# A hybrid decoder layer: the output gates' projection cut into pieces between the steps of the recurrence

**Profile.** The page is one execution under the profiler, slowest core; times in us unless marked ns, Lnnn a source line. Parts: engine busy times, 40 slices in busy tenths (PEclk is TensorE's granted clock), DMA queues, the critical chain, the costliest instruction groups (busy, mean ns, idle before and its releaser), DMA issues.

```text
span 1430.9 us, 21849 instructions
## 1 busy us (share of the span) xinstructions
PE 1396.1 (98%) x9390; PEld 1320.7 (92%) x9390; DVE 628.6 (44%) x963; ACT 360.8 (25%) x520; POOL 111.3 (8%) x123
## 2 busy tenths in 40 slices
PE   7999998999999998999999999999999999999997
PEld 7999996899999996899898989898989898989896
DVE  5322359465322368554424242424242424242427
ACT  5221545422222445642111111111111111111114
POOL 0000355100000166000000000000000000000000
PEclk9999999799999999999999999999999999999999
DMA  5621201234221310221010101010101010101003
GB/s 179 177 88 62 89 31 60 89 111 156 89 88 62 111 37 31 71 104 60 30 60 29 59 30 59 29 59 29 59 29 59 29 59 29 59 29 59 29 1 125
DMA packets 28114, 94.54 MB, mean 66 GB/s; under 512 B 2176, under 2 KB 15648, under 8 KB 19232
## 3 DMA queue, kind: packets, MB, share of 16 engines
q1 hardware_dynamic: 28064, 93.81, 18.7%
HBM read 85.81 MB, written 8.00 MB: 66 GB/s over the span
## 4 chain that ended last, share of the span: by engine, by line
PE 59%; DVE 1%; ACT 1%; issue 0%; DVEq 0%
PE ps L1520 19%; PE ps L1521 19%; PE ps L1522 19%; PE ps L1527 1%; PE ps L1528 1%; PE ps L1558 1%; DVE x_res L1467 0%; PE ps L1708 0%; DVE x_res L1476 0%; PE ps L1762 0%; PE ps L1786 0%; PE ps L1791 0%; DVE b_main L1293 0%; DVE pr_main L1079 0%; ACT pr_main L707 0%
## 5 line engine op out<-in xcount | busy, mean ns | idle before, releaser
L1520 PE MATMUL ps<-f_hi,whi 128*128 128x384 f32 (+1 forms) x1056 | 347.9, 329 | 0.6 <-DVE f_lo L1055 0.6
L1521 PE MATMUL ps<-f_lo,whi 128*128 128x384 f32 (+1 forms) x1056 | 347.7, 329 | 0.0
L1522 PE MATMUL ps<-f_hi,wlo 128*128 128x384 f32 (+1 forms) x1056 | 347.6, 329 | 0.0
L1445 DVE TENSOR_TENSOR gated<-gated,ps 128x384 f32<-128x384 f32 (+1 forms) x66 | 35.1, 532 | 402.7 <-ACT gated L941 402.7
L941 ACT ACTIVATE gated<-ps 128x384 f32<-128x384 f32 (+1 forms) x66 | 31.3, 474 | 667.9 <-PE ps L1522 667.8
L1520 PEld LDWEIGHTS ps<-f_hi,whi 128*128 128x128 f32 x1056 | 198.4, 188 | 1.1 <-issue 0.7
L1521 PEld LDWEIGHTS ps<-f_lo,whi 128*128 128x128 f32 x1056 | 198.4, 188 | 0.5
L1522 PEld LDWEIGHTS ps<-f_hi,wlo 128*128 128x128 f32 x1056 | 198.4, 188 | 0.0
L1520 PE MATMUL ps<-h_hi,whi 128*128 128x256 f32 (+1 forms) x624 | 180.2, 289 | 0.5 <-DVE h_lo L1055 0.4
L1522 PE MATMUL ps<-h_hi,wlo 128*128 128x256 f32 (+1 forms) x624 | 179.7, 288 | 0.0
L1521 PE MATMUL ps<-h_lo,whi 128*128 128x256 f32 (+1 forms) x624 | 179.7, 288 | 0.0
(11 more groups left out here) (270 smaller groups left out, 2033.7 us busy)
## 6 DMA issues: line engine op xcount, KB each, us to landing
raw<-in_wstream_f SPq DMA_DIRECT2D x33, 1024.0 KB, 4.8
raw<-in_wstream_a SPq DMA_DIRECT2D x19, 1024.0 KB, 4.8
raw<-in_wstream_b SPq DMA_DIRECT2D x16, 1024.0 KB, 4.8
x_res<-in_x_prompt SPq DMA_DIRECT2D x12, 512.0 KB, 5.9
out_y_prompt<-x_res SPq DMA_DIRECT2D x7, 512.0 KB, 2.6
x_res<-in_state_hgrn SPq DMA_DIRECT2D x4, 512.0 KB, 8.8
val<-in_x_prompt SPq DMA_DIRECT2D x4, 512.0 KB, 5.7
out_new_hgrn_s<-x_res SPq DMA_DIRECT2D x4, 512.0 KB, 4.7
```

The costliest lines, as they stand in the source:

```text
L1445: nc.vector.tensor_tensor(gated[:, s, 0:w], gated[:, s, 0:w], ps[:, 2 * s + 1, 0:w], ALU.mult).then_inc(gm_done, 1)
L1520: nc.tensor.matmul(out, a_hi, b_hi, start=first, stop=False)
L1521: nc.tensor.matmul(out, a_hi, b_lo, start=False, stop=False)
L1522: return nc.tensor.matmul(out, a_lo, b_hi, start=False, stop=last)
```

**Timings so far.**

| | before |
|---|---|
| median of 3 runs | 1435.81 us (1434.93 to 1437.65) |
| profiled execution, its own time | 1433.11 us |
| its span in the trace | 1430.9 us |
| PE busy | 1396.1 us (98%) |
| DVE busy | 628.6 us (44%) |
| ACT busy | 360.8 us (25%) |
| POOL busy | 111.3 us (8%) |
| granted PE clock, mean | 0.988 |

**Computes.**

```python
h = rmsnorm(x); p = h @ w_in
# group A (4 heads, keys of 64) and group B (4 heads, keys of 128); values and gates 128 wide per head
q_in, k_in = q * exp(b), k * exp(-b)              # b: cumulated log decay inside a chunk of 32
att = where(causal, q_in @ k_in.T, 0)
o = q_in @ S + att @ v
S = exp(b_last) * S + (k * exp(b_last - b)).T @ v
o = o * rsqrt(mean(o * o) + eps) * onorm * silu(gate)
x = x + o @ w_o
x = x + (silu(h2 @ w1) * (h2 @ w3)) @ w2          # h2 = rmsnorm(x), hidden width 2816
```

**Change tried.**

- The four units of output gates leave the ten of the projection and become units of their own (G units) behind the values. They are cut into pieces of 24 matmuls (one tile of 128 features, one pass over columns): 16 pieces in the first half, 8 in the second. `G_PIECES[h][c]` says how many pieces stand at each of four places in step `c`: before the transposed keys, before the scores, before the state products, and before the sums of squares.
- In the second half all feature-major projections take 512 columns in one pass in place of two passes of 256.
- The scores, the outputs and the sums of squares of a step now share banks 0 and 1, the transposed keys and the state products share banks 2 and 3; the gates use 4 to 7. The sums of squares of a step follow its own outputs, not the next step's state products.
- The decayed queries and keys overwrite their sources or stand in a work area inside `x_res`, with one buffer per half in place of two that take turns; a few waits come earlier for that (`d_of` below waits for the scores of the step before).
- The gates' silu was two ACT passes (Silu) and a POOL multiply by the gain. Now ACT computes the sigmoid of each tile as exp, ln(1 + .), exp, in the same table set as the recurrence, and DVE multiplies by the gain and the product in PSUM. The gating of the outputs moves from POOL to DVE (`gate_o`).
- The first tiles of the output projection (`o_tile`) begin inside and right behind the last step.

```diff
+A_UNITS, V_UNITS, G_UNITS, O_UNITS = 6, 4, 4, 4
 L_UNIT = A_UNITS
 L_SIZE = KT_D * RANK2
 V0_UNIT = L_UNIT + 1
-O0_UNIT = V0_UNIT + V_UNITS
+G0_UNIT = V0_UNIT + V_UNITS
+O0_UNIT = G0_UNIT + G_UNITS
 HALF_UNITS = O0_UNIT + O_UNITS
 F0_UNIT = 2 * HALF_UNITS
-A_TILES = 2 * A_UNITS
+A_TILES = 2 * (A_UNITS + G_UNITS)
...
+G_COLS = [[(0, 256), (256, 256 + NS)], [(0, HALF)]]
+G_PIECES = [[(1, 2, 1, 1), (0, 2, 1, 2), (0, 2, 1, 2), (0, 1, 0, 0)],
+            [(1, 1, 0, 1), (0, 1, 0, 1), (0, 1, 0, 1), (0, 1, 0, 0)]]
+def g_pieces(h, c, at):
+    done = sum(sum(G_PIECES[h][m]) for m in range(c)) + sum(G_PIECES[h][c][:at])
+    return range(done, done + G_PIECES[h][c][at])
+def g_piece(h, n):
+    q = n % len(G_COLS[h])
+    g, ft = divmod(n // len(G_COLS[h]), 2)
+    return g, ft, q
+def g_bank(h, g, ft, q):
+    return 4 + 2 * ft + q if h == 0 else (6, 4)[g % 2] + ft
+def o_bank(h, r):
+    return (4, 0)[r % 2] if h == 0 else (4, 6)[r % 2]
...
+            def gate_tiles(h, c, at):
+                last_q = len(G_COLS[h]) - 1
+                for n in g_pieces(h, c, at):
+                    g, ft, q = g_piece(h, n)
+                    if q < last_q:
...
+                    if ft == 0:
+                        act.wait_ge(gp_pe, G_UNITS * h + g + 1)
+                    else:
+                        act.wait_ge(used, u + 1)
+                    bank = g_bank(h, g, ft, 0)
+                    src = (ps[:, bank:bank + 2, 0:256].rearrange("p q (c t) -> p q c t", c=2) if h == 0
+                           else ps[:, bank, :].rearrange("p (q c t) -> p q c t", q=2, c=2))
+                    tile = p_main[:, :, GT + 2 * g + ft, :].rearrange("p (q c) t -> p q c t", q=2)
+                    nc.scalar.activation(tile, src, ACT.Exp, scale=-1.0).then_inc(ge_act, 1)
+                    act.wait_ge(ge_act, m)
+                    nc.scalar.activation(tile, tile, ACT.Ln, bias=ones[:, 0:1]).then_inc(gn_act, 1)
+                    act.wait_ge(gn_act, m)
+                    nc.scalar.activation(tile, tile, ACT.Exp, scale=-1.0).then_inc(gs_act, 1)
+                    if ft == 1:
+                        split_hi(u + 2)
...
+                    else:
+                        src = ps[:, b0, :].rearrange("p (c o t) -> p c o t", c=NSC, o=1)
+                        last = nc.scalar.activation(p_main[:, :, bass.ds(tile, 1), :], src, ACT.Copy)
...
             def d_of(C):
-                c, j = C % NSC, C % 2
-                if c == 0:
-                    dve.wait_ge(h_lo_used, C // NSC + 1)
-                else:
-                    dve.wait_ge(used, HALF_UNITS * (C // NSC) + O0_UNIT)
+                c, h = C % NSC, C // NSC
+                if c == 0 and h == 1:
+                    dve.wait_ge(out_st, 16 * NH)
                 dve.wait_ge(b_done, C + 1)
-                if C >= 2:
-                    dve.wait_ge(att_pe, 2 * (C - 1))
-                    dve.wait_ge(pool_k, C - 1)
+                if C >= 1:
+                    dve.wait_ge(att_pe, 2 * C)
+                    dve.wait_ge(pool_k, C)
                 b = b_main[:, c].rearrange("p s (c t) -> p (s c) t", t=CH)
-                nc.vector.tensor_tensor(k_out[j][:].rearrange("p s (c t) -> p (s c) t", t=CH),
+                nc.vector.tensor_tensor(k_out[h].rearrange("p s (c t) -> p (s c) t", t=CH),
                                         b[:, :, CH - 1:CH].broadcast_to((P, SLOTS * NCH, CH)), b,
                                         ALU.subtract).then_inc(d_done, 1)
...
+            def gate_tiles(h, c, at):
...
+                    src = (ps[:, bank:bank + 2, 0:256].rearrange("p q (c t) -> p q c t", c=2) if h == 0
+                           else ps[:, bank, :].rearrange("p (q c t) -> p q c t", q=2, c=2))
+                    tile = p_main[:, :, GT + 2 * g + ft, :].rearrange("p (q c) t -> p q c t", q=2)
+                    dve.wait_ge(gs_act, m)
+                    if h == 0:
+                        nc.vector.tensor_copy(p_samp[:, GT + 2 * g + ft, :], ps[:, bank + 1, 256:256 + NS])
+                    last = nc.vector.scalar_tensor_tensor(out=tile, in0=src, scalar=gain, in1=tile,
+                                                          op0=ALU.mult, op1=ALU.mult)
+                    last.then_inc(gt_dve, 1)
+                    if ft == 1:
+                        dve.sem_inc(ev_v, 1)
+                        split_lo(u + 2)
+            def gate_o(C):
+                c, h = C % NSC, C // NSC
+                dve.wait_ge(gt_dve, 2 * G_UNITS * (h + 1))
+                dve.wait_ge(on_dve, 2 * (C + 1))
+                o = p_main[:, c, 0:NH, :]
+                nc.vector.tensor_tensor(o, o, p_main[:, c, GT:GT + NH, :], ALU.mult).then_inc(og_dve, 1)
...
+                def gates(c, at):
+                    for n in g_pieces(h, c, at):
+                        g, ft, q = g_piece(h, n)
+                        u = u0 + G0_UNIT + g
+                        s = slot_of(u)
+                        if ft == 0 and q == 0:
+                            pe.wait_ge(lo_done, u + 1)
+                        if h == 0 and g == 0:
+                            pe.wait_ge(ev_a, 2 + act_copies_before(u - 1))
+                            pe.wait_ge(ev_v, u + 1)
+                        elif h == 0:
+                            pe.wait_ge(gt_dve, 2 * (g - 1) + ft + 1)
+                        elif g < 2:
+                            pe.wait_ge(ev_a, 2 + act_copies_before(u0 + G0_UNIT))
+                            pe.wait_ge(ev_v, u0 + G0_UNIT + 2)
+                        else:
+                            pe.wait_ge(gt_dve, 2 * G_UNITS + 2 * (g - 2) + ft + 1)
+                        w_hi = whi[s][:].rearrange("p (k n) -> p k n", k=KT_D)
+                        w_lo = wlo[s][:].rearrange("p (k n) -> p k n", k=KT_D)
+                        a = slice(ft * P, (ft + 1) * P)
+                        col, w = G_COLS[h][q]
                         for k in range(KT_D):
-                            if low:
-                                last = nc.tensor.matmul(o, h_lo[:, k, a], w_hi[:, k],
-                                                        start=(k == 0 and t % 2 == 0), stop=False)
-                            else:
-                                nc.tensor.matmul(o, h_hi[:, k, a], w_hi[:, k], start=False, stop=False)
-                                last = nc.tensor.matmul(o, h_hi[:, k, a], w_lo[:, k], start=False,
-                                                        stop=(k == KT_D - 1 and (t % 2 == 1 or t == 4)))
-                    last.then_inc(h_lo_used if low else used, 1)
+                            last = three(ps[:, g_bank(h, g, ft, q), 0:w], w_hi[:, k, a], w_lo[:, k, a],
+                                         h_hi[:, k, col:col + w], h_lo[:, k, col:col + w], k == 0, k == KT_D - 1)
+                        if q == len(G_COLS[h]) - 1:
+                            last.then_inc(used if ft else gp_pe, 1)
                 def sums(C):
                     for g in range(2):
                         pe.wait_ge(osq_act, 2 * C + g + 1)
-                        nc.tensor.matmul(ps[:, 2 + g, :].rearrange("p (n t) -> p n t", n=4), ones,
+                        nc.tensor.matmul(ps[:, g, :].rearrange("p (n t) -> p n t", n=4), ones,
                                          sum_place(C, g), start=True, stop=True).then_inc(ss_pe, 1)
...
+                        elif h == 0 and r == 1:
+                            pe.wait_ge(s_ln, 2)
+                            pe.wait_ge(st_done, NSC)
+                        else:
+                            pe.wait_ge(ev_v, u + 1)
+                    if r == 0:
+                        pe.wait_ge(ol_dve, split_count(C0 + t) if t < 4 else NSC + 1)
+                    w_hi = whi[s][:].rearrange("p (k n) -> p k n", k=KT_D)
...
+                    o = ps[:, o_bank(h, r) + t // 2, 256 * (t % 2):256 * (t % 2 + 1)]
...
                 C0 = NSC * h
                 for c in range(NSC):
                     C = C0 + c
                     j = C % 2
+                    gates(c, 0)
                     pe.wait_ge(pool_k, C + 1)
-                    if c >= 2:
-                        pe.wait_ge(ln_act, 2 * (C - 1))
+                    if c == 0:
+                        pe.wait_ge(ev_a, 2 + act_copies_before(u0 + G0_UNIT))
+                        pe.wait_ge(ev_v, u0 + G0_UNIT + 2)
+                    else:
+                        pe.wait_ge(st_done, C)
                     for slot in range(SLOTS):
-                        bank, at = (kT_bank(c), slot) if slot < 4 else (kT_bank(c) + 1, slot - 4)
-                        last = nc.tensor.transpose(ps[:, bank, at * P:(at + 1) * P], k_st[:, slot, :], ident)
+                        bank, at = (2, slot) if slot < 4 else (3, slot - 4)
+                        last = nc.tensor.transpose(ps[:, bank, at * P:(at + 1) * P], e_neg[h][:, slot, :], ident)
                     last.then_inc(kt_pe, 1)
-                    if c == 0:
```

(168 more changed lines are left out.)

345 lines of the change are left out of this document (139 added, 206 removed).

**Outcome.** Run time went up by 1.6%.

| | before | changed |
|---|---|---|
| median (4 runs each) | 1435.9 us | 1457.2 us (1456.33 to 1459.82) |
| ratio to before | | 1.0158, 95% interval 1.0143 to 1.0173 |
| span of the profiled execution | 1430.9 us | 1454.5 us |
| PE busy | 1396.1 us | 1407.1 us |
| DVE busy | 628.6 us | 645.0 us |

A forecast was written before the change was run, and what follows sets the result against it. The prediction took TensorE to bound the kernel, starved only in the recurrence, where DVE was full. Waits 8, clock 6.5 and 512-column passes 8 summed to 22.5 us saved, so 1413 us, range 1401 to 1427.

The forecast's parts named there:

- DVE's work spreads over about 100 us and no longer limits: In the recurrence: roughly 50 us of dense gate projection per recurrence spreads DVE's work, so DVE stops limiting TensorE.
- I expect 7 to 9 of the 14 us of waits back: TensorE's recurrence waits for transposed keys (11.2 us) and decayed keys (2.9 us): 7 to 9 us saved, rest returning.
- Of the clock I expect 6 to 7 us back: Clock lost around the recurrences, 10.4 us of full clock: 6 to 7 us regained, small sample matmuls staying.
- The prediction's own base: The 10.4 us of full clock counted as lost, over 220 to 280 us and 540 to 560 us.
- 512-column passes: 7 to 12 us, say 8: Second half's projections: 480 fewer matmuls, one 512-column for two 256-column ones, saving 7 to 12 us, taken as 8.
- The price of 0.208 us: Time assumed for one 512-column matmul, 5/24 us, perhaps 0.22, against 0.117 us for one of 256 columns.
- The way to the other side: Rival: single buffers, shared banks cost some 3 us in eight steps, clock falls four times; 1443 us; slower got 0.09.
- The three terms of the sum: Savings forecast from waits, clock and 512-column passes: 8 + 6.5 + 8 = 22.5 us.

**Why the prediction was wrong.**

**The main cause.** VectorE (DVE) splits each weight unit for the projections: it computes the unit's low part, 2.3 to 3.4 us. The changed kernel puts this split, for a unit that is needed a step later or more, into DVE's queue ahead of two short instructions on the chain: the masking of the scores and the update of the state. TensorE (PE) then stood 21.0 us for the mask and 3.1 us for the state, and the clock fell behind these waits. With only the eight splits moved behind the state update the kernel took 1425.5 us, 31.7 us less than the changed kernel's 1457.2 and 0.5% less than the kernel before (ratio 0.9947, 0.9930 to 0.9964). In the first step of the second half the last score was issued at 505.48 us, the split ran from 506.07 to 509.48 us, and the mask began at 509.41 us. The Trainium skill, page "PSUM — Partial Sum Buffer", section "Engine vs sequencer instructions", says that the queues of ScalarE, VectorE and GpSimd are strict FIFO. The traces agree: the mask began at the end of the split, 3.9 us after its scores.

**"DVE's work spreads over about 100 us and no longer limits."** This is the step that failed. The first half of it was right: DVE went from 19.97 busy us of 20 to 9 to 14. The second does not follow. Load tells whether an engine can keep up; what PE waits for is the one instruction it needs, and that one stood behind another that nobody needed yet. On a DVE that was idle for 5.8 of 20 us the mask still came 3.9 us after its scores.

**"I expect 7 to 9 of the 14 us of waits back", the rest returning as short waits.** The changed kernel has 13.0 us more of waits, not 8 less. The prediction did look at the right place: it said that scores, outputs and sums share two banks and that the second half has no piece of the gates' projection between scores and outputs. The wait came just there. In five steps without such a piece PE waited 3.64 to 4.79 us for the mask; in the one step with a piece and the split ahead of the mask too it waited 0.50 us. But the prediction gave all new waits together 5 to 7 us, since it did not ask what DVE does before the mask. With the splits moved the waits fell from 17.2 us in the kernel before to 10.5, so the mechanism of filling PE with gate pieces works and was sized a little high (6.7 us against 8).

**"Of the clock I expect 6 to 7 us back."** Wrong in both kernels. The changed kernel lost 13.8 us more than the kernel before: each of the four waits of the second half, 3.64 to 4.78 us long, was followed by a stretch at a granted clock of 0.50, that is 1.2 GHz. With the mask moved ahead of the split PE waited 0.2 us at most between scores and outputs there, and the clock was 1.00 from 500 to 560 us, with the same small matmuls in the same order, so the waits and not the mix of matmuls brought it down. The Trainium skill, page "TensorE: Matmul & The Clock Gate", section "HAM oscillation — how this bites in real kernels", describes such a fall, paid again at each wait, for a kernel that waits on DMA. The traces agree, with waits on VectorE in its place: four waits, and 10.4 us of clock lost from 500 to 620 us.

With the splits moved the clock won nothing on balance either: 15.4 us lost, as in the kernel before. The recurrence lost none, but what lies behind its first half lost more. There 10.2 us went with the sample tokens' matmuls of 8 and 16 columns, 274 to 298 us, where PE is busy throughout and the clock reads 0.50 (8.5 us in the kernel before, 268 to 288 us). Another 5.1 us followed two waits that the kernel before does not have, 2.6 us for the normalisation of the last step and 3.1 us for the gated sample outputs. Why the sample tokens' stretch grew was not tried. The prediction's own base was short as well: it summed 10.4 us from four stretches, and left out 0.83 at 280 to 300 us and 0.92 at 560 to 580 us, 5.0 us more.

**"512-column passes: 7 to 12 us, say 8."** The term was mis-sized. Alone in the kernel before, these passes gave 2.2 us (ratio 0.9984, 0.9973 to 0.9995). The price of 0.208 us was a count of 24 matmuls in 5 us, and such a count takes in those that only overlap the window's edges, each of them 0.39 us long in the trace; the starts lie 0.227 us apart in the feed-forward stage and 0.235 us in this projection. With 0.235 for one against 0.238 for two the 480 pairs are worth about 1.5 us.

**The way to the other side** that the prediction named, each step waiting some 3 us with the clock falling four times, came true in size: waits of 3.64 to 4.79 us in five of eight steps, and a clock loss of 10.4 us in the second half alone. It blamed single buffers and shared banks for it, and these alone do not do it: with the banks and buffers shared as in the change, but the splits elsewhere, the waits between scores and outputs were 0.6 us at most. It got a chance of 0.09, and its sum comes to 1444 us rather than the stated 1443 (1435.8 + 24 + 20 - 36); the kernel took 1457.2. Sharing may still have a part: since scores and outputs share banks, the state's part of the outputs (1.64 us of matmuls) waits for the mask too. Whether banks of their own for the outputs would have hidden that much of each wait was not tried, since the gates' pieces use the other banks; nor was a gate piece between scores and outputs in the second half.

The three terms of the sum, corrected by what the runs measured (6.7 for the waits, 0 for the clock, 2.2 for the passes), give 8.9 us and 1427 us; the kernel with the splits moved took 1425.5.

**What to carry to other kernels.**

When work is moved between the steps of a dependent chain, write down for each engine's queue what stands directly ahead of the instruction that the bottleneck engine waits for, and when that is ready; the busy share of the engine does not tell it. Long work without haste, such as preparing the next weights, belongs behind the short instruction on the chain, not where its inputs become ready. Where it cannot go there, independent work on the bottleneck engine at that place hid most of the wait in the one step that had it (0.50 us left). On TensorE the waits of 3.6 to 4.8 us cost more than their length: in the second half four of them, 15.7 us together, came with 10.4 us of lost clock.

**What the runs showed of the hardware.**

- The same split of a weight unit on DVE takes 2.28 to 2.29 us, and 3.41 to 3.42 us in the six places of the changed kernel where a GpSimd (POOL) operation on SBUF, the decayed queries, starts 0.22 us before it. POOL's timeline of the changed kernel ahead of the slow split at 506.07 us:

```profile
505.85 1.49 POOL L545 TENSOR_TENSOR p_main<-p_main,fac 128x768 f32<-128x768 f32 x1 [3.93 <-PE ps L1914]
```

  That operation ends at 505.85 + 1.49 = 507.34 us, and 507.34 + 2.28 = 509.62 us is about where the split ends (506.07 + 3.41 = 509.48). The Trainium skill, page "SBUF — State Buffer", section "SBUF: two separate sides", says that a DVE instruction with two SBUF inputs and a GpSimd instruction that reads SBUF share ports, which the first to start holds for its whole length. The trace agrees within 0.2 us. By this estimate some 1.1 us (3.41 - 2.28) of the 3.64 us wait is contention. With the splits moved none took over 2.3 us.
- Each of the four waits of 3.64 to 4.78 us of PE in the second half was followed by 3.4 to 6.9 us at half clock (from the clock lost in stretches of 2 us, times two), and one of 2.36 us in the kernel with the mask ahead of the split by about 3.4 us. The wait of 9.1 us ahead of PE's first matmul was not: the clock reads 1.00 in the first 40 us.
- The clock also reads 0.50 in matmuls of 8 and 16 columns with PE busy throughout, for 17 us in the kernel before and 24 us in the changed one.
- Matmuls in fp32r with a new stationary tile each time are 0.119 us apart at 256 columns, 0.235 us at 512 in the projection and 0.227 us at 512 in the feed-forward stage: the time per column hardly falls with the width, so wider passes save little.
- A count of matmuls in a window of 5 us (24, where a spacing of 0.227 us allows 22) made one too cheap by 8%; the distance of two starts in the timeline does not err so.
